# Turning the background modulation's partial sums by transposes, in the next unit's first tile

## The chip, the cores and the metric

The kernel runs on one core of one Trainium2 chip. The metric is the device time of one execution in microseconds (us), as the median of three runs.

## What is computed

Two layers of a diffusion-style transformer in float32, over 512 latent tokens and 256 context tokens of width 1024. Each layer is modulated by vectors that come from a conditioning vector `c` (and `c_ctx` for the context tokens):

```python
silu_c, silu_cc = silu(c), silu(c_ctx)
for l in range(2):
    mod  = split(silu_c  @ w_mod[l] + b_mod[l], 6)   # shift, scale, gate of the mixer; the same of the FFN
    modc = split(silu_cc @ w_mod[l] + b_mod[l], 6)
    u = modulate(rmsnorm(h, g_mix_pre[l]), mod[0], mod[1])
    y = token_mixers(u, uc, w_in[l], ...)            # four branches: window GQA, mLSTM, MLA, differential
    h = h + mod[2] * rmsnorm(y, g_mix_post[l])
    u = modulate(rmsnorm(h, g_ffn_pre[l]), mod[3], mod[4])
    h = h + mod[5] * rmsnorm(swiglu(u, w_gate_up[l], w_down[l]), g_ffn_post[l])
```

`w_mod[l]` is 1024 x 6144. It is this product, a row vector times a wide matrix, twice per column (once for `c`, once for `c_ctx`), that the change is about.

## The kernel before

**Phases and units.** The program is a list of phases (`plan()`): gemm phases, attention, mLSTM, and "close" phases that end a layer half. A gemm phase is a list of groups (`misc`, `b_v`, `d_k`, `up0`, ...), a group is a number of weight units, and a unit is 2048 columns of weights per partition, which make two output tiles (`j` = 0 and 1) of eight chunks `k` each. A product is made three times in split precision (high by high, low by high, high by low). With the context tokens a tile is two banks of 384 columns, so a unit is 96 matmuls; with the latent tokens alone it is one bank of 512 columns, and a unit is 48 matmuls.

**What each engine does for a unit.** SyncE loads the raw weights. ScalarE makes `w_hi` (line 1682), VectorE makes `w_lo` (line 2253, `split`), TensorE multiplies (`chunk_product`, line 1059), ScalarE or VectorE takes the tile out of PSUM. TensorE waits for `w_lo_done` at a unit's start. The instructions of each engine stand in one fixed order, so a wait holds up all that is behind it on that engine.

**The first unit after a seam.** After the opening and after a close phase the first group is `early`: its first unit's tiles are made while the phase before still ends. After a close phase one more tile is `ahead`: the first tile of the second unit has its first half of columns made inside the close, and `gemm_unit` makes only the other half (`ahead_part`, line 1071) before it goes on to tile `j` = 1.

**Background modulation.** The opening computes the first 8 of the 24 column units of layer 0's modulation. The other 40 (16 of layer 0, and 24 of layer 1) are computed one at a time beside the weight units of six gemm phases (`Background`): 7 beside `misc` of layer 0, 6 beside `d_k`, 11 beside `up0`, then 7 beside `misc` and 6 beside `d_k` of layer 1, and 3 beside `up0` of layer 1, one for every third unit there. For background unit `i`:

- SyncE loads 1 MB of `w_mod` (`load_back`) into one of two slots.
- VectorE (`back_sums`, lines 2509 and 2511) multiplies the eight chunks of 256 columns by the scalar `silu_c` of each partition and adds them up, for `c` and for `c_ctx`: 16 instructions. What is left is `part`, 128 partitions x 2 x 256, a partial sum in each partition. It does this ahead of the evictions of the same unit, right behind `split`; in an early unit it does it behind that unit's evictions.
- TensorE (`back_unit`, `part_product`, line 1041) adds over the partitions by four float32 products of `part` with a column of ones, each of which writes one column of PSUM bank 7. It does this for background unit `i` at the end of weight unit `i + 1`, behind that unit's last tile. The last one of a phase stands behind the last weight unit, together with the one before it.
- At the start of the next phase VectorE adds the bias to the columns of bank 7 (`modulation`, line 2532).

The phases `misc` and `d_k` end with a meeting of all engines, before mLSTM and before `prep_d`; `up0` runs on into the next gemm without one for TensorE.

Of the kernel before, what the change touches and what calls it, by code (L numbers as in the profile page):

```python
# [335 lines left out]
def build(nc, x, c, ctx_in, c_ctx, w_mod, b_mod, g_mix_pre, g_mix_post, g_ffn_pre, g_ffn_post, w_in, a_sink,  # L336
# [4 lines left out]
    with stack:  # L341
# [126 lines left out]
        back_summed, back_used, first_summed = sem("back_summed"), sem("back_used"), sem("first_summed")  # L468
# [291 lines left out]
        def _(sp):  # L760
# [5 lines left out]
            def load_back(bk, it, i):  # L766

                q = bk.b0 + i + 2 * bk.per * it
                if not isinstance(it, int) or q - bk.b0 >= 2:
                    sp.wait_ge(back_summed, q - 1)  # L770
# [152 lines left out]
        def _(pe):  # L923
# [55 lines left out]
            def summed_columns(at, pair):  # L979

                pe.wait_ge(first_summed, at + 1)
# [63 lines left out]
            def back_unit(bk, it, i):  # L1045
                pe.wait_ge(back_summed, bk.b0 + i + 1 + 2 * bk.per * it)
                at = 4 * bk.at(i + 2 * bk.per * it)[1] if isinstance(it, int) else 4 * (bk.first + i) + 8 * bk.per * it
                for j in range(2):
                    last = part_product(back_part(bk, (bk.b0 + i) % 2), j, at)
                last.then_inc(back_used, 1)  # L1050
# [277 lines left out]
            def gemm(groups, bk):  # L1328
# [10 lines left out]
                if bk is not None:  # L1339
                    for i in bk.rest(sum(g.n for g in groups) - 1):  # L1340
                        back_unit(bk, 0, i)
# [901 lines left out]
        def _(dve):  # L2243
# [12 lines left out]
            def gemm_unit(g, it, s, bk, at):  # L2256
# [5 lines left out]
                static = isinstance(it, int)  # L2262
                behind = bk.behind(at + s + (2 * it if static else 0)) if bk is not None else []
                if not first or not g.early:
                    for i in behind:
                        back_sums(bk, 0 if static else it, i,
                                  (lambda: prepare_b(g.layer, 3)) if g.name == "b_q" and first else None)
# [942 lines left out]
```

## Time and profile before

| | |
|---|---|
| Median of 3 runs | 3219.41 us (3219.18 to 3222.85) |
| Span of the profiled execution | 3218.7 us |
| TensorE busy with matmuls | 3126.4 us, 97% of the span |
| VectorE busy | 1670.8 us, 52% |
| ScalarE busy | 1160.2 us, 36% |
| Granted TensorE clock, mean | 0.998 |

The profiled execution gives a span from the first to the last instruction; the median of the runs is 0.7 us above it. PE is TensorE's matmul side and PEld its weight loads, DVE is VectorE, ACT is ScalarE, POOL is GpSimd. A name with a q at the end is an engine's sequencer. Every matmul stands behind one weight load, so a stretch without PEld rows is one in which TensorE stands still.

### The profile page before, as it was taken

The numbers are of one execution on the slowest core, as the hardware profiler recorded it, in microseconds if no ns is written. First come the engines' busy times: TensorE is split into PE (matmuls) and PEld (weight loads), VectorE is DVE, ScalarE is ACT, GpSimd is POOL, SyncE is SP. The second block draws the span as 40 slices with busy tenths as digits, with TensorE's granted clock in tenths as the row PEclk, the third lists the DMA queues.
The fourth block names the chain that finished last, engine by engine and source line by source line (L and its number), as shares of the span: only waits on it lengthen the run. The fifth ranks groups of instructions, "written<-read, shape, count | busy, mean of one in ns | idle before, by whom it ended". The sixth has DMA issues, their size and how long they took to land. (4 is left out here: it accounts for less than half of the span.)

```text
span 3218.7 us, 46159 instructions
## 1 busy us (share of the span) xinstructions
PE 3126.4 (97%) x18246; PEld 2823.1 (88%) x18246; DVE 1670.8 (52%) x3086; ACT 1160.2 (36%) x1961; POOL 229.4 (7%) x184
## 2 busy tenths in 40 slices
PE   8999999999999999999999999999999999899998
PEld 6999989998899789999999988878877887788887
DVE  5645355333356866753223575545444588564334
ACT  4233344333313544322212433334343236442323
POOL 1001100100021020000000010110100110100000
PEclk9999999999999999999999999999999999999999
DMA  8311410320151124531222552141321521443333
GB/s 287 120 42 65 133 44 17 128 66 27 65 178 53 40 79 138 164 114 55 74 65 58 155 164 86 62 136 40 105 66 40 177 79 40 141 147 97 106 87 103
DMA packets 353232, 309.33 MB, mean 96 GB/s; under 512 B 40638, under 2 KB 329356, under 8 KB 351756
## 3 DMA queue, kind: packets, MB, share of 16 engines
q1 hardware_dynamic: 331022, 240.65, 24.9%
q10 hardware_dynamic: 22014, 65.99, 5.6%
q8 instruction: 133, 2.18, 0.3%
q14 instruction: 63, 0.52, 0.1%
HBM read 272.89 MB, written 33.29 MB: 95 GB/s over the span
## 5 line engine op out<-in xcount | busy, mean ns | idle before, releaser
L1059 PE MATMUL ps<-u_hi,w_hi 128*128 128x384 f32 (+1 forms) x2040 | 588.8, 351 | 4.4 <-issue 3.0
L1059 PE MATMUL ps<-u_hi,w_lo 128*128 128x384 f32 (+1 forms) x2040 | 582.8, 348 | 0.0
L1059 PE MATMUL ps<-u_lo,w_hi 128*128 128x384 f32 (+1 forms) x2040 | 582.8, 348 | 0.0
L2253 DVE TENSOR_TENSOR w_lo<-w_raw,w_hi 128x2048 fp32r<-128x2048 f32 x129 | 298.2, 2312 | 348.1 <-ACT w_hi L1682 345.5
L1059 PEld LDWEIGHTS ps<-u_hi,w_hi 128*128 128x128 f32 x2040 | 369.2, 188 | 26.7 <-issue 7.3
L1059 PEld LDWEIGHTS ps<-u_hi,w_lo 128*128 128x128 f32 x2040 | 372.4, 188 | 18.6
L1059 PEld LDWEIGHTS ps<-u_lo,w_hi 128*128 128x128 f32 x2040 | 372.6, 188 | 17.9
L1418 PE MATMUL ps<-u_hi,w_hi 128*128 128x384 f32 (+1 forms) x816 | 306.3, 375 | 5.1 <-ACT space L2046 2.7
L1682 ACT ACTIVATE w_hi<-w_raw 128x2048 fp32r<-128x2048 f32 x129 | 246.1, 1908 | 150.2 <-issue 68.7
L1418 PE MATMUL ps<-u_hi,w_lo 128*128 128x384 f32 (+1 forms) x816 | 296.9, 364 | 0.2
L1418 PE MATMUL ps<-u_lo,w_hi 128*128 128x384 f32 (+1 forms) x816 | 294.1, 360 | 0.0
L2511 DVE SCALAR_TENSOR_TENSOR space<-space,silu_c 128x256 f32<-128x256 f32 x574 | 252.9, 482 | 10.4
L1736 ACT ACTIVATE space<-ps 128x768 f32<-128x768 f32 (+3 forms) x102 | 76.7, 752 | 494.6 <-PE ps L1059 486.9
L2774 DVE TENSOR_REDUCE mx<-ps 128x1 f32<-128x768 f32 (+3 forms) x200 | 156.3, 781 | 122.0 <-PE ps L1454 94.6
L1496 PEld LDWEIGHTS ps<-space 128*128 128x128 f32 x1472 | 178.2, 191 | 40.4 <-issue 15.2
L1496 PE MATMUL ps<-space 128*128 128x128 f32 (+1 forms) x1472 | 197.9, 280 | 6.9 <-DVE space L2816 3.0
L1418 PEld LDWEIGHTS ps<-u_hi,w_hi 128*128 128x128 f32 x816 | 154.1, 189 | 20.3 <-ACT space L2046 5.9
L2286 DVE TENSOR_TENSOR space<-space,ps 128x768 f32<-128x768 f32 (+1 forms) x44 | 36.1, 821 | 251.3 <-PE ps L1059 243.2
L1418 PEld LDWEIGHTS ps<-u_hi,w_lo 128*128 128x128 f32 x816 | 153.7, 188 | 10.0 <-issue 1.2
L1418 PEld LDWEIGHTS ps<-u_lo,w_hi 128*128 128x128 f32 x816 | 154.1, 189 | 8.0
L1719 ACT ACTIVATE hid_hi<-space 128x768 fp32r<-128x768 f32 (+3 forms) x44 | 32.5, 739 | 313.9 <-DVE space L2286 313.9
L1071 PE MATMUL ps<-u_hi,w_hi 128*128 128x384 f32 (+1 forms) x400 | 129.8, 324 | 12.4 <-POOL u_lo L3092 5.1
(308 smaller groups left out, 5195.8 us busy)
## 6 DMA issues: line engine op xcount, KB each, us to landing
w_raw<-in_w_in SPq DMA_DIRECT2D x288, 256.0 KB, 3.8
w_raw<-in_w_gate_up SPq DMA_DIRECT2D x176, 256.0 KB, 3.9
space<-in_w_mod SPq DMA_DIRECT2D x40, 1024.0 KB, 5.3
w_raw<-in_w_down SPq DMA_DIRECT2D x114, 192.0 KB, 2.9
w_raw<-in_w_branch SPq DMA_DIRECT2D x64, 256.0 KB, 3.5
w_raw<-in_w_out SPq DMA_DIRECT2D x48, 256.0 KB, 3.8
m_scratch<-space ACTq DMA_DIRECT2D x3, 3072.0 KB, 9.9
space<-m_scratch ACTq DMA_DIRECT2D x3, 3072.0 KB, 10.3
```

Source lines behind the costliest of these rows:

```text
L1059: last = nc.tensor.matmul(ps[:, 2 * (t % 2) + b, 0:a1 - a0], wv[w][:, k, j * P:(j + 1) * P], xx[:, k, a0:a1], start=(k == 0 and w == 0 and ...
L1071: last = nc.tensor.matmul(ps[:, bank, at:at + cols.stop - cols.start], wv[w][:, k, j * P:(j + 1) * P], xx[:, k, cols], start=(k == 0 and w ...
L1418: last = nc.tensor.matmul(ps[:, fill_bank, 0:cols.stop - cols.start], wv[w][:, k, j * P:(j + 1) * P], xx[:, k, cols], start=k == 0 and m = ...
L1496: last = nc.tensor.matmul(ps[:, 6, h * dv:(h + 1) * dv], pt_buf[i % 2][:, bi * P:(bi + 1) * P], v, start=bi == 0, stop=bi == len(keys) - 1)
L1682: A(w_hi[slot][:, :], w_raw[slot][:, :], ACT.Copy).then_inc(w_hi_done, 1)
L1719: A(hid_hi[:, kk, toks(g.lat)], space[:, 30 + s:31 + s, toks(g.lat)], ACT.Copy).then_inc(hid_hi_done, 1)
L1736: A(tile_at(dst_tile(g, it, s, j), g.lat), acc_of(g, it, s, j, t), ACT.Copy if g.kind == "copy" else ACT.Sigmoid, scale=HD ** -0.5 if g.na ...
L2253: V.tensor_tensor(w_lo[slot][:, :], w_raw[slot][:, :], w_hi[slot][:, :].bitcast(F32), ALU.subtract).then_inc(w_lo_done, 1)
L2286: V.tensor_tensor(tile_at(30 + s, g.lat), tile_at(30 + s, g.lat), acc(t % 2, g.lat), ALU.mult).then_inc(hid_ready, 1)
L2511: ins = V.scalar_tensor_tensor(part[:, sg], w, silu_c[:, k, sg:sg + 1], part[:, sg], ALU.mult, ALU.add)
L2774: own.did(V.reduce_max(mx[:, c4:c4 + 1], view, AX))
```

## The change

TensorE no longer adds over the partitions. It turns the 2 x 256 partial sums by four 128 x 128 transposes into the whole of bank 7, and VectorE adds them up along the free axis into `mod_t` (`back_add`). TensorE does its part for background unit `i` in weight unit `i + 1` as before, but in the middle of the first tile (before chunk 4 of 8); where that tile is the `ahead` one, before its remaining half. VectorE does `back_add` of unit `i - 1` right ahead of `back_sums` of unit `i`, and the last one at the end of the phase. One bank now serves all units, so TensorE also waits for the add before (`back_added`), and VectorE waits for the transposes (`back_turned`). The counter `first_summed` is merged into `back_summed`.

```diff
-            def back_unit(bk, it, i):
-                pe.wait_ge(back_summed, bk.b0 + i + 1 + 2 * bk.per * it)
-                at = 4 * bk.at(...)[1] ...
+            def back_unit(bk, i):
+
+                q, part = bk.b0 + i, back_part(bk, (bk.b0 + i) % 2)
+                pe.wait_ge(back_summed, len(MOD_DVE) + q + 1)
+                if q:
+                    pe.wait_ge(back_added, q)
                 for j in range(2):
-                    last = part_product(back_part(bk, (bk.b0 + i) % 2), j, at)
-                last.then_inc(back_used, 1)
+                    for sg in range(2):
+                        at = (2 * j + sg) * P
+                        last = nc.tensor.transpose(ps[:, 7, at:at + P], part[:, sg, j * P:(j + 1) * P], ident[:, :])
+                last.then_inc(back_turned, 1)
...
             def gemm_unit(g, it, s, bk, at):
+                behind = bk.behind(at + s + 2 * it - 1) if bk is not None and at + s + 2 * it else []
...
                         if ahead_tile(g, it, s, j):
+                            for i in behind:
+                                back_unit(bk, i)
                             ahead_part([g], 1, 0, KD)
                         for k in () if ahead_tile(g, it, s, j) else range(g.kc):
+                            if j == 0 and k == g.kc // 2:
+                                for i in behind:
+                                    back_unit(bk, i)
                             chunk_product(g, slot, t, j, k)
...
-                    if bk is not None and j == g.nt - 1:
-                        static = isinstance(it, int)
-                        before = at + s - 1 + (2 * it if static else 0)
-                        for i in bk.behind(before) if before >= 0 or not static else ():
-                            back_unit(bk, 0 if static else it, i)
...
-            def back_sums(bk, it, i, within=None):
-                q = bk.b0 + i + 2 * bk.per * it
-                if not isinstance(it, int) or q >= 2:
-                    dve.wait_ge(back_used, q - 1)
+            def back_sums(bk, i, within=None):
+                q = bk.b0 + i
+                if i:
+                    back_add(bk, i - 1)
                 dve.wait_ge(back_landed[slot], ...)
...
-            def modulation(ll, first, end, bank=7):
-                own.did(V.tensor_tensor(mod_t[:, ll, first:end],
-                                        ps[:, bank, 2 * first:2 * end].rearrange("p (f s) -> p f s", s=2),
+            def back_add(bk, i):
+
+                layer, unit = bk.at(i)
+                dve.wait_ge(back_turned, bk.b0 + i + 1)
+                V.reduce_sum(mod_t[:, layer, 2 * unit:2 * unit + 2, :].rearrange("p f s -> p (f s)"),
+                             ps[:, 7, :].rearrange("p (c n) -> p c n", n=P), AX).then_inc(back_added, 1)
+
+            def modulation(ll, first, end):
+                own.did(V.tensor_tensor(mod_t[:, ll, first:end], mod_t[:, ll, first:end],
                                         vec[:, ll, first:end].unsqueeze(2).to_broadcast([P, end - first, 2]), ALU.add))
...
                 if bk is not None:
+                    dve.wait_ge(back_added, bk.b0 + bk.end - bk.first)
                     for ll, first, end in bk.stretches():
                         modulation(ll, 2 * first, 2 * end)
...
+                    if bk is not None:
+                        back_add(bk, bk.end - bk.first - 1)
```

## Rows read from the trace of the kernel before

**Rows 1.** The page: busy time of each engine.

```profile
PE 3126.4 (97%) x18246; PEld 2823.1 (88%) x18246; DVE 1670.8 (52%) x3086; ACT 1160.2 (36%) x1961; POOL 229.4 (7%) x184
```

**Rows 2.** Groups of instructions, each shape apart: busy us, mean ns.

```profile
L1041 PEld LDWEIGHTS ps<-ones,space 128*128 128x128 f32 x328 | 41.2, 191 | 1.7 <-DVEq L2528 0.8 <-issue 0.4
...
L2928 DVE TENSOR_REDUCE b_max<-ps 128x4 f32<-128x512 f32 x20 | 13.6, 682 | 0.4 <-PE ps L1565 0.3
```

**Rows 3.** Timeline of PEld at one background unit's products (start us, us, what).

```profile
97.83 0.19 PEld L1059 LDWEIGHTS ps<-u_hi,w_lo 128*128 128x128 f32 x1
98.00 1.03 PEld L1041 LDWEIGHTS ps<-ones,space 128*128 128x128 f32 x8
98.95 0.30 PEld L1059 LDWEIGHTS ps<-u_hi,w_hi 128*128 128x128 f32 x2
```

**Rows 4.** Timeline of PEld at four transposes between matmuls of the same kind.

```profile
126.03 0.53 PEld L1397 LDWEIGHTS ps<-ident,space 128*128 128x128 f32 x4
126.53 0.30 PEld L1059 LDWEIGHTS ps<-u_hi,w_hi 128*128 128x128 f32 x2
```

**Rows 5.** Timeline of PEld, second unit of layer 1's misc phase into its third.

```profile
1899.23 0.97 PEld L1041 LDWEIGHTS ps<-ones,space 128*128 128x128 f32 x8 [0.19 <-DVEq L2528]
1901.62 0.31 PEld L1059 LDWEIGHTS ps<-u_hi,w_hi 128*128 128x128 f32 x2 [1.41 <-DVE w_lo L2253]
```

**Rows 6.** Timeline of PEld in the second unit of five background phases.

```profile
67.31 0.36 PEld L1059 LDWEIGHTS ps<-u_hi,w_hi 128*128 128x128 f32 x2
...
930.55 0.19 PEld L1059 LDWEIGHTS ps<-u_hi,w_hi 128*128 128x128 f32 x1
...
1306.50 0.19 PEld L1071 LDWEIGHTS ps<-u_hi,w_hi 128*128 128x128 f32 x1 [0.36 <-issue]
...
1885.94 0.19 PEld L1071 LDWEIGHTS ps<-u_hi,w_hi 128*128 128x128 f32 x1 [0.51 <-issue]
...
2555.83 0.19 PEld L1059 LDWEIGHTS ps<-u_hi,w_hi 128*128 128x128 f32 x1
```

**Rows 7.** Timeline of DVE: first background sums of the same five phases.

```profile
68.75 0.62 DVE L2509 TENSOR_SCALAR space<-space,silu_c 128x256 f32<-128x256 f32 x2 [6.55 <-DMA space<-in_w_mod]
69.40 6.38 DVE L2511 SCALAR_TENSOR_TENSOR space<-space,silu_c 128x256 f32<-128x256 f32 x14
...
928.56 6.38 DVE L2511 SCALAR_TENSOR_TENSOR space<-space,silu_c 128x256 f32<-128x256 f32 x14
...
1310.97 6.38 DVE L2511 SCALAR_TENSOR_TENSOR space<-space,silu_c 128x256 f32<-128x256 f32 x14
...
1892.74 6.38 DVE L2511 SCALAR_TENSOR_TENSOR space<-space,silu_c 128x256 f32<-128x256 f32 x14
...
2551.41 6.38 DVE L2511 SCALAR_TENSOR_TENSOR space<-space,silu_c 128x256 f32<-128x256 f32 x14
```

**Rows 8.** Timeline of PEld in layer 0's up0, middle of a unit's first tile.

```profile
1376.57 0.19 PEld L1059 LDWEIGHTS ps<-u_hi,w_hi 128*128 128x128 f32 x1
```

**Rows 9.** Timeline of DVE in the same unit: its background sums begin.

```profile
1377.77 0.61 DVE L2509 TENSOR_SCALAR space<-space,silu_c 128x256 f32<-128x256 f32 x2
```

**Rows 10.** Timeline of DVE, last background sums beside layer 1's d_k.

```profile
2622.25 6.38 DVE L2511 SCALAR_TENSOR_TENSOR space<-space,silu_c 128x256 f32<-128x256 f32 x14
```

**Rows 11.** Timeline of PEld at the same place, into prep_d.

```profile
2628.74 0.97 PEld L1041 LDWEIGHTS ps<-ones,space 128*128 128x128 f32 x8 [0.65 <-DVEq L2528]
2630.02 0.31 PEld L1397 LDWEIGHTS ps<-ident,space 128*128 128x128 f32 x3 [0.32 <-POOLq L539]
```

**Rows 12.** Timeline of PEld at the end of layer 0's d_k, into prep_d.

```profile
1013.16 1.92 PEld L1041 LDWEIGHTS ps<-ones,space 128*128 128x128 f32 x16
1015.40 0.20 PEld L1397 LDWEIGHTS ps<-ident,space 128*128 128x128 f32 x2 [0.32 <-POOLq L539]
```

**Rows 13.** Busy time by stretch (us), instructions, then PEclk, the granted clock, and DMA.

```profile
1901.80:1905.30 3.50, 3.50 (x12) 3.50 (x13) 3.36 (x10) 0.22 (x1) 0.00 (x0) 0.51 1.08 361
1905.30:1908.70 3.40, 3.40 (x22) 3.40 (x21) 3.15 (x9) 0.00 (x0) 0.00 (x0) 1.00 0.43 137
```

More of the change, by code:

```diff
@@ L467, in build @@
         back_landed = [sem(f"back_landed{i}") for i in range(2)]
-        back_summed, back_used, first_summed = sem("back_summed"), sem("back_used"), sem("first_summed")
+        back_summed, back_turned, back_added = sem("back_summed"), sem("back_turned"), sem("back_added")
         sum_step = sem("sum_step")
@@ L769, in load_back @@
                 if not isinstance(it, int) or q - bk.b0 >= 2:
-                    sp.wait_ge(back_summed, q - 1)
+                    sp.wait_ge(back_summed, len(MOD_DVE) + q - 1)
                 slot = (bk.b0 + i) % 2
@@ L979, in summed_columns @@
             def summed_columns(at, pair):
-                pe.wait_ge(first_summed, at + 1)
+                pe.wait_ge(back_summed, at + 1)
                 pe.wait_ge(pair_made, pair)
@@ L1043, in part_product @@
                 return last
-            def back_unit(bk, it, i):
-                pe.wait_ge(back_summed, bk.b0 + i + 1 + 2 * bk.per * it)
-                at = 4 * bk.at(i + 2 * bk.per * it)[1] if isinstance(it, int) else 4 * (bk.first + i) + 8 * bk.per * it
+            def back_unit(bk, i):
[3 more added lines that the diff above has]
+                    pe.wait_ge(back_added, q)
                 for j in range(2):
-                    last = part_product(back_part(bk, (bk.b0 + i) % 2), j, at)
-                last.then_inc(back_used, 1)
+                    for sg in range(2):
+                        at = (2 * j + sg) * P
+                        last = nc.tensor.transpose(ps[:, 7, at:at + P], part[:, sg, j * P:(j + 1) * P], ident[:, :])
+                last.then_inc(back_turned, 1)
             def chunk_product(g, slot, t, j, k):
@@ L1340, in gemm @@
                     for i in bk.rest(sum(g.n for g in groups) - 1):
-                        back_unit(bk, 0, i)
+                        back_unit(bk, i)
                 if groups[-1].name in SQUARED:
@@ L2261, in gemm_unit @@
                     split(g, it, s)
-                static = isinstance(it, int)
-                behind = bk.behind(at + s + (2 * it if static else 0)) if bk is not None else []
+                behind = bk.behind(at + s + 2 * it) if bk is not None else []
                 if not first or not g.early:
                     for i in behind:
-                        back_sums(bk, 0 if static else it, i,
-                                  (lambda: prepare_b(g.layer, 3)) if g.name == "b_q" and first else None)
+                        back_sums(bk, i, (lambda: prepare_b(g.layer, 3)) if g.name == "b_q" and first else None)
                 for j in range(g.nt):
@@ L2344, in gemm_unit @@
                     for i in behind:
-                        back_sums(bk, 0, i)
+                        back_sums(bk, i)
             def merged_low(k, lat):
@@ L2466, in sums @@
                     if end == KD:
-                        dve.sem_inc(first_summed, 1)
+                        dve.sem_inc(back_summed, 1)
                 for t in range(NT):
@@ L2514, in chunk_sums @@
                 dve.wait_ge(sum_step, 2 * KD * unit + 2 * ks[-1] + 2)
-            def back_sums(bk, it, i, within=None):
-                q = bk.b0 + i + 2 * bk.per * it
-                slot = (bk.b0 + i) % 2
-                if not isinstance(it, int) or q >= 2:
-                    dve.wait_ge(back_used, q - 1)
-                dve.wait_ge(back_landed[slot], 16 * ((bk.b0 + i) // 2 + 1) + 16 * bk.per * it)
+            def back_sums(bk, i, within=None):
+                q = bk.b0 + i
+                slot = q % 2
+                if i:
+                    back_add(bk, i - 1)
+                dve.wait_ge(back_landed[slot], 16 * (q // 2 + 1))
                 if within is not None:
@@ L3023, in _ @@
                     for i in bk.rest(sum(g.n for g in arg)) if bk is not None else ():
-                        back_sums(bk, 0, i)
+                        back_sums(bk, i)
+                    if bk is not None:
+                        back_add(bk, bk.end - bk.first - 1)
                 elif kind == "opening":
```

## The prediction, made before the changed kernel was run

> **What bounds the kernel now.** I read the page first. TensorE is busy with matmuls for 97% of the span [rows 1], and the chain that ended last is nearly all TensorE's. So time taken off TensorE's queue is gained one for one, a wait of TensorE is lost one for one, and VectorE's time costs only where TensorE waits for it. Next I read the groups of instructions for what each added and removed operation costs here. Then, since the change moves a wait, I laid TensorE's and VectorE's timelines beside each other in all six phases that carry background work. The question there is not what the work costs but when VectorE's partial sum is ready, and at what point of its queue TensorE will now ask for it. Last I read the granted clock by stretches, because the answer turned out to be "it will stand still".
>
> **What TensorE saves.** A float32 product with the column of ones leaves two weight loads in the trace: 328 for 164 products [rows 2]. The eight of one background unit push the next matmul from 98.00 to 98.95 us, 0.95 us [rows 3]. A float32 transpose leaves one load and one matmul, and four of them between the same kind of matmuls take from 126.03 to 126.53, 0.50 us [rows 4]. So each background unit gives back 0.45 us of TensorE's queue. I use this for 34 of the 40 units, 15.3 us. The six beside layer 1's `d_k` are costed apart.
>
> **What VectorE does more.** One reduction of 128 x 512 from PSUM to 128 x 4. Another line of the kernel does just this shape in 682 ns [rows 2], so 0.7 us with its wait. In a usual unit it is hidden. In a unit of `up0` the middle of the first tile is at 1376.57 [rows 8], the transposes would be done some 0.5 + 0.3 us later, at 1377.4, and VectorE comes to the sums at 1377.77 [rows 9]: no wait, and the sums end 0.7 us later, at about 1385.5, with the next taker in the next unit 17.5 us further on. If that cover were gone, each of the 11 units would cost up to 0.7 us.
>
> **Where it is not hidden: the first background unit of a phase.** Its old products stood at the end of the second weight unit, and now TensorE asks in the middle of that unit's first tile. Where that tile is the `ahead` one (layer 0's `up0`, layer 1's `misc`) it asks ahead of the whole rest of the unit. The first sums of a phase are late by themselves: VectorE waits for 1 MB of `w_mod` (6.55 us at 68.75, [rows 7]), and in an early unit it does them behind the evictions. Nothing in the change makes them earlier. TensorE executes in order, so all of the weight unit's matmuls stand behind the wait. With about 0.1 us for the semaphore:
>
> - layer 0 `misc`: sums end at 69.40 + 6.38 = 75.78 [rows 7], asked for at 67.31 [rows 6]: 8.6 us
> - layer 0 `d_k`: 934.94 against 930.55: 4.5 us
> - layer 0 `up0`: 1317.35 against 1306.50: 10.9 us
> - layer 1 `misc`: 1899.12 against 1885.94: 13.3 us
>
> Together 37.3 us. The second units of these phases are not late again, because the following sums run while TensorE is made up to them.
>
> **Layer 1 `misc` gives something back.** TensorE waited there 1.41 us for `w_lo` [rows 5], and right behind that it ran in a stretch granted 0.51 of the clock, the lower of its levels (1.2 against 2.4 GHz), with 12 matmuls where the next stretch of nearly the same length had 22 [rows 13]: ten matmuls at some 0.16 us, 1.6 us. When TensorE comes 11 us later, `w_lo` is there. Both go: 3.0 us.
>
> **Layer 1 `d_k` is bound by VectorE.** From its first sums at 2550.8 to the end of the last at 2622.25 + 6.38 = 2628.63 [rows 10] VectorE goes from sums to rotary work to `split` to sums without a pause, and TensorE already waits 0.65 us for the last of them [rows 11]. Five adds now stand in that chain: 5 x 0.7 = 3.5 us. Then the end: 0.1 + 0.50 + 0.28 (a transpose's own passage) + 0.68 (the last add) + 0.32 (the meeting) = 1.9 us, where 2628.63 to 2630.02 was 1.4. Together 4.0 us later, and the waits that TensorE has on the way (2.1 us at 2555.83 [rows 6, 7], about 3 us in the fifth unit) lie inside this.
>
> **The other ends.** `misc` of both layers and layer 0's `d_k` end with a meeting. There two units' products and the meeting take 1013.16 to 1015.40, 2.24 us [rows 12]. After the change it is 0.50 in mid-unit and then 0.50 + 0.28 + 0.68 + 0.32 = 1.78, in all 2.28: the 0.9 us of saving that I counted for two units isn't had, 0.94 us each, 2.8 us.
>
> **The clock behind a stand.** Behind a stand of 1.41 us the clock fell for a stretch that cost 1.6 us [rows 5, 13]. The four stands are 4.5 us and longer, so I take this price once for each: 6.4 us. The bounds are nothing and twice that, as no row shows a stand so long. The Trainium skill says in "TensorE: Matmul & The Clock Gate", Part 1, that the throttled state is the default and only activity lifts it. By that rule all four fall, with the same 6.4 us in the sum, and without it the sum would be 25.8 us; the row at 1901.80 agrees with it, at 0.51.
>
> **The sum.** -15.3 (products to transposes) + 37.3 (four stands) - 3.0 (waits and slow clock that go) + 4.0 (layer 1 `d_k`) + 2.8 (three ends) + 6.4 (clock) = +32.2 us. On the span of 3218.7 us this is 3250.9; the median of the runs is 0.7 us above the span, so 3252 us, 1.0% slower. Less than 0.2% (6.4 us) is what a measurement of this kernel can't tell from no change.
>
> **The rivals.**
>
> 1. *The stands cost only the lower clock's bound of nothing*, or part of them is taken back because TensorE finds ready what it waited for before: 3252 - 6.4 = 3245 us. For it: short idle stretches mostly left the clock at 1.00. Against it: these are several times longer.
> 2. *The clock stays low twice as long behind each stand*: 3252 + 6.4 = 3258 us. For it: a longer stand than any in the trace. Against it: the one stretch that I can read recovered by 1905.30 [rows 13].
> 3. *VectorE waits for the transposes in usual units*, as the margin is only 0.4 us [rows 8, 9]. Its sums, and after them the evictions behind them, then slide. In `up0` and the `misc` phases VectorE has some 3 us of slack per unit, so this costs nothing at first. If it piles up as in layer 1's `d_k`, also in layer 0's (five adds, 3.5 us, and waits of some 1 us in three units), it gives 3258 to 3260 us.
> 4. *The other side: faster.* The first sums are not late where TensorE asks. Of the 37.3 us only the first unit of each phase counts, so it decides whether the first `w_mod` load or VectorE's place for these sums comes earlier than before. If it were early by 13 us, only the saving, the ends and layer 1's `d_k` stay, -15.3 + 2.8 + 4.0 = -8.5: 3211 us. So the change is faster once the stands and their clock are under 8.5 us in total. Against it: neither the load's place in SyncE's queue nor the sums' place in VectorE's changes, so VectorE's rows at 68.75 to 1892.74 [rows 7] should stand still against the phase's start.
>
> **How the numbers follow.** Forecast 0.66, rival 1 0.12, rival 2 0.09, rival 3 0.08, rival 4 0.04, and 0.01 for no change within 0.2%. The stands are read to about 1 us; the clock gives 6.4 either way, the d_k phases 3 up. The range 3240 to 3262 us takes in rivals 1 to 3. Slower by over 0.2% has 0.95, within 0.2% 0.01, faster 0.04.
>
> **What would show it.** In the profile of the changed kernel: 160 transposes at some 275 ns in place of 320 loads with `ones`; 40 reductions of about 0.68 us; idle time of PEld ahead of the new transposes, released by VectorE's `back_summed`, of about 8.6, 4.5, 11 and 13 us at four places and 2 and 3 us in layer 1's `d_k`; the granted clock at about half behind each of the four; the layer 1 stretch at 1901.80 back at full clock. The prediction is wrong if those idle times are missing or if later phases run shorter than before and take them back.

## The result: 1.0% slower, and the profile after

| | before | after |
|---|---|---|
| median of the runs (four each), us | 3220.22 (3219.18 to 3222.85) | 3254.78 (3248.77 to 3257.46) |
| ratio, 95% interval | 1 | 1.0099 (1.0086 to 1.0111) |
| span of the profiled execution, us | 3218.7 | 3252.9 |
| mean granted clock | 0.998 | 0.991 |

The forecast was 3252 us and slower. By its own sum the span would be 3250.9 us; it is 3252.9.

First the page of the changed kernel, busy time of each engine, which answers to [rows 1].

```profile
PE 3120.3 (96%) x18086; PEld 2813.8 (87%) x18086; DVE 1690.2 (52%) x3126; ACT 1161.0 (36%) x1961; POOL 222.2 (7%) x184
```

Then its groups by line and shape: busy time, mean ns of one, idle time before them and its releaser. They answer to [rows 2].

```profile
L2538 DVE TENSOR_REDUCE mod_t<-ps 128x4 f32<-128x512 f32 x40 | 27.4, 685 | 17.4 <-PE ps L1054 17.4
...
L1054 PE MATMUL ps<-ident,space 128*128 128x128 f32 x160 | 26.1, 288 | 39.9 <-DVEq L2532 39.9
...
L1054 PEld LDWEIGHTS ps<-ident,space 128*128 128x128 f32 x160 | 20.6, 148 | 43.6 <-issue 24.9 <-DVEq L2532 16.9
```

Of the 328 loads with `ones` at line 1041, 320 are gone (the 8 left belong to the opening), 160 transposes stand in their place, and 43.6 us of idle time lie ahead of them. The waits of the engine show how few places that is (line waited for: us in total, times, the longest).

```profile
PEld ps L1054 <- issue: 24.9, 2, 13.4
...
PEld ps L1054 <- DVEq L2532: 16.9, 4, 8.7
```

Six waits hold 41.8 of the 43.6 us. "Issue" as the releaser says only that the profile found none: the two waits so marked end 0.28 us behind the end of VectorE's sums, as the timelines below show.

**The four stands.** A stand is a stretch in which TensorE waits ahead of a unit's transposes and does nothing. PEld's timeline of the changed kernel at the first transposes of five background phases, and last at the fourth ones of layer 1's `d_k` (it answers to [rows 6]). The column behind the instruction count is the idle time ahead.

```profile
66.80 0.36 PEld L1064 LDWEIGHTS ps<-u_hi,w_lo 128*128 128x128 f32 x2
...
75.84 0.71 PEld L1054 LDWEIGHTS ps<-ident,space 128*128 128x128 f32 x4 [8.68 <-DVEq L2532]
...
944.29 0.71 PEld L1054 LDWEIGHTS ps<-ident,space 128*128 128x128 f32 x4 [4.62 <-DVEq L2532]
...
1332.29 0.72 PEld L1054 LDWEIGHTS ps<-ident,space 128*128 128x128 f32 x4 [11.50 <-issue]
...
1922.62 0.71 PEld L1054 LDWEIGHTS ps<-ident,space 128*128 128x128 f32 x4 [13.42 <-issue]
...
2592.12 0.42 PEld L1054 LDWEIGHTS ps<-ident,space 128*128 128x128 f32 x4 [1.35 <-DVEq L2532]
...
2634.16 0.42 PEld L1054 LDWEIGHTS ps<-ident,space 128*128 128x128 f32 x4 [2.23 <-DVEq L2532]
```

VectorE's timeline of the changed kernel at three of these places (it answers to [rows 7]).

```profile
68.70 0.61 DVE L2512 TENSOR_SCALAR space<-space,silu_c 128x256 f32<-128x256 f32 x2 [6.70 <-DMA space<-in_w_mod]
69.35 6.38 DVE L2514 SCALAR_TENSOR_TENSOR space<-space,silu_c 128x256 f32<-128x256 f32 x14
...
1324.98 0.62 DVE L2512 TENSOR_SCALAR space<-space,silu_c 128x256 f32<-128x256 f32 x2 [0.84 <-DMA space<-in_w_mod]
1325.63 6.38 DVE L2514 SCALAR_TENSOR_TENSOR space<-space,silu_c 128x256 f32<-128x256 f32 x14
...
1915.08 7.26 DVE L2514 SCALAR_TENSOR_TENSOR space<-space,silu_c 128x256 f32<-128x256 f32 x14
```

Read the two together: the sums end at 69.35 + 6.38 = 75.73 us and the transposes start at 75.84; they end at 1332.01 and 1922.34, and the transposes start at 1332.29 and 1922.62. Between 67.16 and 75.84 us TensorE does nothing, although all its weights are there. The stands are 8.68, 4.62, 11.50 and 13.42 us, where 8.6, 4.5, 10.9 and 13.3 were forecast.

**The clock behind them.** Stretches of the changed kernel: us, busy time and instructions of PE, PEld, DVE, ACT and POOL, granted clock, DMA share and GB/s. They answer to [rows 13]. The first four take in the end of a stand and the matmuls behind it, as long as the clock is down; the last begins where it is back.

```profile
71.80:78.60 6.80, 2.76 (x10) 2.76 (x11) 6.52 (x11) 0.00 (x0) 0.00 (x0) 0.50 0.37 111
942.20:949.00 6.80, 4.70 (x16) 4.71 (x17) 6.51 (x12) 0.00 (x0) 0.00 (x0) 0.50 0.55 175
1324.50:1338.10 13.60, 5.78 (x20) 5.81 (x21) 12.62 (x26) 0.45 (x1) 0.00 (x0) 0.50 0.90 259
1911.60:1928.60 17.00, 5.95 (x20) 5.98 (x21) 13.67 (x26) 0.56 (x1) 1.27 (x1) 0.50 0.82 266
1928.70:1934.00 5.30, 5.30 (x34) 5.01 (x33) 4.77 (x13) 0.95 (x2) 0.00 (x0) 1.00 0.33 91
```

PE is busy for 2.8, 4.7, 5.8 and 6.0 us at half the clock, 19.2 us in all, so about 9.6 us are lost (an estimate: half of that busy time) where the prediction had 6.4. The Trainium skill says in "TensorE: Matmul & The Clock Gate", Part 1, that the throttled state is the default and that activity lifts it; the trace agrees, as the clock stands at 0.50 behind each of the four and is back at 1.00 only after some microseconds of matmuls.

**Where the time went, phase by phase.** For each background phase I took the start of a weight load at its seam and that of the one at the next phase's, in both timelines of PEld. In layer 0's `up0` and layer 1's `misc` the first is the last load ahead of the place where the changed kernel now stands.

| phase | before, us | after, us | longer by | forecast |
|---|---|---|---|---|
| layer 0 `misc` | 63.21 to 174.28 | 63.05 to 181.82 | 7.7 | 8.0 |
| layer 0 `d_k` | 909.79 to 1015.40 | 918.90 to 1029.33 | 4.8 | 4.3 |
| layer 0 `up0` | 1305.95 to 1478.95 | 1320.61 to 1502.68 | 9.1 | 7.6 |
| layer 1 `misc` | 1885.23 to 1984.95 | 1909.01 to 2019.96 | 11.2 | 9.7 |
| layer 1 `d_k` | 2535.07 to 2630.02 | 2570.00 to 2667.22 | 2.3 | 4.0 |
| layer 1 `up0` | 2850.98 to 2960.43 | 2886.98 to 2995.15 | -1.3 | -1.35 |

The forecast column is the sum's own terms, laid out by phase: its stand, 1.6 us of clock where there is one, less 0.45 us a unit, with the meeting's 0.94 us and layer 1's 3.0 us. The six phases hold 33.8 of the 34.2 us between the spans. The other 0.4 us are what is left of differences of both signs between the phases. The largest are 1.57 us more, where only the changed kernel has a short stretch at half the clock (at 437 us), and 1.20 us less, where only the kernel before has one (at 2762 us).

### The profile page after: what moved, and what is told of

It is laid out like the page before. It is cut to its first block, busy times and chain, and to the rows that moved or that the text cites. A ratio compares the mean times of both kernels' runs of the same rounds, so it can differ in the third digit from the quotient of the medians.

```text
span 3252.9 us, 45880 instructions
## 1 busy us (share of the span) xinstructions
PE 3120.3 (96%) x18086; PEld 2813.8 (87%) x18086; DVE 1690.2 (52%) x3126; ACT 1161.0 (36%) x1961; POOL 222.2 (7%) x184
## 4 chain that ended last, share of the span: by engine, by line
PE 49%; DVE 5%; ACT 2%; issue 2%; DMA 1%; POOL 0%; POOLq 0%; ACTq 0%; DVEq 0%
PE ps L1064 32%; PE ps L1423 5%; PE ps L1076 4%; PE ps L1501 2%; PE ps L1459 2%; DVE space L2514 1%; PE ps L1487 1%; DMA space<-in_w_mod 1%; PE ps L1453 1%; DVE w_lo L2258 1%; PE ps L1054 0%; PE ps L1642 0%; ACT w_hi L1687 0%; DMA space<-m_scratch 0%; DVE mx L2784 0%
```

## The experiments

Ten kernels, each beside runs of the kernel before on the same chip, whose medians were 3221.55, 3221.03 and 3220.46 us. "Longer" and "shorter" by phase are against the kernel before, measured as in the table above. Line numbers move by a few from kernel to kernel.

**1. The transposes and adds at the products' old place.** The transposes and adds stay, but TensorE asks at the old point; to leave VectorE the time, the add of a unit comes two sums later, and two adds stand at a phase's end.

```diff
...
-                            if j == 0 and k == g.kc // 2:
-                                for i in behind:
-                                    back_unit(bk, i)
...
+                    if j == g.nt - 1:
+                        for i in behind:
+                            back_unit(bk, i)
...
-                if i:
-                    back_add(bk, i - 1)
+                lag = 1 if bk.sparse else 2
+                if i >= lag:
+                    back_add(bk, i - lag)
...
+                        if not bk.sparse:
+                            back_add(bk, bk.end - bk.first - 2)
```

> Transposes and adds are kept, but they stand at the old place, at the end of the second weight unit; the add of background unit i - 2 stands ahead of the sums of i, and two adds stand at the end of a phase (beside layer 1's up0 nothing is delayed but the place). Theory (the four first stands and the clock behind them are the loss, and each unit's transposes save 0.45 us): 3220 - 40 x 0.45 = 3202, and at the three meetings the last two turns and adds stand one behind the other, some 2 us each more, so 3207 to 3212 us. Rival (the loss is in the transposes, the shared bank or VectorE's added work, wherever they stand): 3245 us or more.

3226.49 us (3221.95 to 3227.95), ratio 1.0013 (1.0004 to 1.0022). The four stands are gone, and with them 28 of the 34 us; but I had expected 3207 to 3212 us, a gain over before, and there is none. Layer 0's `misc` and `d_k` are 1.2 and 0.9 us shorter, layer 1's `misc` and `d_k` 0.7 and 1.0 us longer, and layer 0's `up0` is 2.6 us longer and runs on slowly behind. Its end, PEld's timeline of this kernel:

```profile
1472.03 0.53 PEld L1054 LDWEIGHTS ps<-ident,space 128*128 128x128 f32 x4
...
1479.08 0.71 PEld L1054 LDWEIGHTS ps<-ident,space 128*128 128x128 f32 x4 [6.51 <-issue]
```

and VectorE's timeline of this kernel at the same place:

```profile
1476.07 2.29 DVE L2256 TENSOR_TENSOR w_lo<-w_raw,w_hi 128x2048 fp32r<-128x2048 f32 x1 [0.84 <-ACT w_hi L1685]
1478.28 0.68 DVE L2537 TENSOR_REDUCE mod_t<-ps 128x4 f32<-128x512 f32 x1
1480.24 0.69 DVE L2537 TENSOR_REDUCE mod_t<-ps 128x4 f32<-128x512 f32 x1 [1.27 <-PE ps L1054]
```

There is one bank for the transposes, so the last unit's can't start before the last but one's are added up. That add, at 1478.28, stands behind evictions and a `split` in VectorE's order, and TensorE waits 6.51 us for it. Then the clock is down, as the stretch of this kernel shows (columns as above):

```profile
1475.10:1485.30 10.20, 5.93 (x19) 5.59 (x20) 4.60 (x9) 0.94 (x1) 0.00 (x0) 0.50 0.24 71
```

Read this as a wait of the same kind as the four stands, at the other end of the phase.

**2. The products at the new place.** The kernel before, with its products moved to the middle of the next unit's first tile and nothing else.

```diff
+                            if j == 0 and k == g.kc // 2:
+                                for i in behind:
+                                    back_unit(bk, 0, i)
...
-                        for i in bk.behind(before) if before >= 0 or not static else ():
-                            back_unit(bk, 0 if static else it, i)
```

> The kernel before with its products with ones, only moved to the new place in the middle of the first tile. Theory: the same stands as in the changed kernel (8.7, 4.6, 11.5 and 13.4 us idle) and the same slow clock, without the saving: 3255 + 40 x 0.45 - 3 for the three meetings, so 3265 to 3273 us. Rival (the place costs nothing by itself): 3220 us.

3265.91 us (3264.0 to 3267.12), ratio 1.0136 (1.0121 to 1.0152), inside what was expected. Its timeline of PEld in layer 0's `up0`:

```profile
1335.21 0.93 PEld L1041 LDWEIGHTS ps<-ones,space 128*128 128x128 f32 x4 [11.55 <-issue]
```

The move alone makes the stand, 11.55 against 11.50 us. With the products the kernel is 11 us slower than with transposes. Without layer 1's `d_k` the phases differ by 3.0, 2.1, 4.5, 1.3 and 1.5 us, 12.4 in all, and 15.3 - 2.8 = 12.5 is what the prediction's saving less its three meetings comes to. Phase by phase the differences are up to 0.9 us off the sum's terms; at the first and the fourth stand the clock is down for 10.2 and 13.7 us here, against 6.8 and 17.1 us in the changed kernel. So the two halves of the change pull in opposite directions: the move costs, and the transposes give back about what was counted for them.

**3. The four stands filled with work.** The changed kernel, with matmuls of no use (46, 24, 60 and 70 of 384 columns, into the bank that the transposes use) ahead of the wait in the first unit of four phases.

```diff
+WARM = {(0, 8): 46, (0, 15): 24, (0, 21): 60, (1, 8): 70}
...
+                if i == 0:
+                    for _ in range(WARM.get((bk.layer, bk.first), 0)):
+                        nc.tensor.matmul(ps[:, 7, 0:TOK // 2], u_hi[:, 0, 0:P], u_hi[:, 0, 0:TOK // 2],
+                                         start=True, stop=True)
```

> The changed kernel with 46, 24, 60 and 70 idle matmuls of 384 columns into bank 7 ahead of the wait of the first background unit of the four phases, of no use but to keep TensorE busy for most of the stand. Theory: the stands stay as long, but the clock stays at full behind them; in the changed kernel's profile it is low for about 19 us behind the four stands, half of it lost, so 9 us less: 3245 to 3248 us. Rival (the low clock costs nothing that counts): 3255 us.

3240.18 us (3238.21 to 3243.74), ratio 1.0062 (1.0048 to 1.0076): 14.6 us less than the changed kernel, more than expected. PEld's timeline of this kernel in the first phase:

```profile
67.46 7.99 PEld L1051 LDWEIGHTS ps<-u_hi 128*128 128x128 f32 x46
...
75.99 0.42 PEld L1059 LDWEIGHTS ps<-ident,space 128*128 128x128 f32 x4 [0.54 <-DVEq L2537]
```

and the stretch behind its third stand (columns as above):

```profile
1326.00:1332.00 6.00, 6.00 (x36) 6.00 (x37) 5.87 (x10) 0.81 (x1) 0.00 (x0) 1.00 0.89 263
```

TensorE still can't go on before the sums are done, at the same time as before, but it is busy meanwhile, and 36 matmuls run in 6.0 us where the changed kernel's stretch at half the clock had 20 in 5.78. The four phases are 1.5, 2.6, 3.0 and 2.7 us shorter than the changed kernel's, 9.7 us in all, which agrees with the 9.6 us of its windows. The other 5 us lie outside the four phases; this execution has no stretch at half the clock but in its last 6 us, while the changed one has three more short ones, at 437, 1836 and 2635 us. Why they are missing there too is not shown.

**4. Shorter first sums.** The first background unit of five phases sums up only 2 of its 8 chunks and leaves the other 6 out, so its partial sum is ready some 5.5 us earlier; the modulation that it leaves is incomplete.

```diff
+                elif i == 0 and not bk.sparse:
+                    chunk_sums(back_part(bk, slot), back_raw(bk, slot), len(MOD_DVE) + q, range(2))
+                    dve.sem_inc(sum_step, 2 * (KD - 2))
```

> The changed kernel, but the first background unit of five phases sums only 2 of its 8 chunks (6 chunks are left out), 12 instructions of 0.456 us less: 5.5 us. Theory (VectorE's end of these sums sets the stand): the stands fall from 8.7, 4.6, 11.5 and 13.4 to 3.2, 0, 6.0 and 7.9 us, 21 us less, layer 1's d_k another 1 us, and the clock up to 4 us: 3229 to 3234 us. Rival (something else that comes last, such as the add or the bank, releases TensorE): 3250 us or more.

3228.29 us (3223.21 to 3230.01), ratio 1.0017 (1.0008 to 1.0026), 0.7 us below the range expected. The stand in layer 0's `up0`, PEld's timeline of this kernel:

```profile
1314.60 0.71 PEld L1054 LDWEIGHTS ps<-ident,space 128*128 128x128 f32 x4 [6.11 <-issue]
```

The stands are 3.01, 0, 6.11 and 8.29 us, each 5.1 to 5.7 us less, or gone. That ties them to the end of the first sums.

**5. A small add.** The add reads one column of each 128, so the modulation that it leaves is incomplete. VectorE's adds then take 0.15 us each.

```diff
-                             ps[:, 7, :].rearrange("p (c n) -> p c n", n=P), AX).then_inc(back_added, 1)
+                             ps[:, 7, :].rearrange("p (c n) -> p c n", n=P)[:, :, 0:1], AX).then_inc(back_added, 1)
```

> The changed kernel, but VectorE's add reads one column of each 128 (it adds 4 numbers instead of 512; the modulation is not right), some 0.5 us less each. Beside layer 1's d_k the changed kernel moved what follows by 1.0 us, not by 4.0. Theory A (each add there fills time in which the first sum instruction, 1.65 us in place of 0.61, had been waiting beside a GpSimd operation): with a small add the first sum instructions go back to more than 1.04 us and that phase keeps its length within 1 us; elsewhere only the ends of three phases gain 0.5 us each: 1.5 to 3 us less than the changed kernel. Theory B (the adds lengthen VectorE's chain one for one): that phase shortens by 2.5 us, 4 to 5 us less in all.

3248.39 us (3246.09 to 3249.35), ratio 1.0084 (1.0069 to 1.01): 6.4 us less than the changed kernel in the median, more than either theory gave, so the total decides nothing. Layer 1's `d_k` alone is 2.6 us shorter than the changed kernel's (2565.38 to 2659.99). That is what the second theory gave for it (2.5 us), and not the first (the same length within 1 us). The other phases give 2.0 us together, and the rest lies outside them. So by its length the phase speaks for adds that cost their time; but at two of its adds the rows show what the first theory said. First the kernel before, a stretch of VectorE and one of GpSimd beside layer 1's `d_k`:

```profile
2588.20 3.38 POOL L3062 TENSOR_TENSOR space<-space 128x512 f32<-128x512 f32 x1 [1.47 <-DVEq L2727]
...
2590.35 1.64 DVE L2509 TENSOR_SCALAR space<-space,silu_c 128x256 f32<-128x256 f32 x2
```

Then the changed kernel:

```profile
2623.83 3.39 POOL L3075 TENSOR_TENSOR space<-space 128x512 f32<-128x512 f32 x1 [1.47 <-DVEq L2737]
...
2625.99 0.68 DVE L2538 TENSOR_REDUCE mod_t<-ps 128x4 f32<-128x512 f32 x1
2626.59 1.04 DVE L2512 TENSOR_SCALAR space<-space,silu_c 128x256 f32<-128x256 f32 x2
```

And this experiment:

```profile
2618.43 3.39 POOL L3075 TENSOR_TENSOR space<-space 128x512 f32<-128x512 f32 x1 [1.48 <-DVEq L2737]
...
2620.58 0.15 DVE L2538 TENSOR_REDUCE mod_t<-ps 128x4 f32<-128x4 f32 x1
2620.66 1.57 DVE L2512 TENSOR_SCALAR space<-space,silu_c 128x256 f32<-128x256 f32 x2
```

The pair that opens the sums takes 0.6 us elsewhere, and 1.64 us where GpSimd's operation is still under way; that one ends at 2591.58, and the sums' next rows start at 2592.03. In the changed kernel the add, which reads PSUM, runs into just this time at its usual 0.68 us, and the pair is down to 1.04. With the small add it is back at 1.57. In all three the pair ends 3.8 us behind the start of GpSimd's operation, so at this place the add costs next to nothing. This is the third add; the same happens once more, at the fourth (2641.60). Of the 2.6 us, some 0.6 are not VectorE's: at the phase's end the changed kernel's last transposes come 0.75 us behind the last sums (2664.87 to 2665.62), behind a wait of 2.23 us and a stretch at half the clock, and here, with no such stretch in the phase, 0.11 us behind (2658.92 to 2659.03). The Trainium skill says in "SBUF — State Buffer", Who interferes with whom, that `tensor_scalar` can take the port pair that VectorE and GpSimd share, that the one that comes first holds it for its whole instruction while the other is blocked, and that `tensor_reduce` never contends for it on trn2; the rows agree, 1.64 and 1.57 us for the pair against 0.68 for the add.

**6. As 1, but the last but one's transposes earlier.** They move from the end of the last unit to the middle of its second tile, and their add stands right behind the last sums.

```diff
+                            if j == g.nt - 1 and k == g.kc // 2:
+                                for i in near_end:
+                                    back_unit(bk, i)
...
+                if not bk.sparse and i == bk.end - bk.first - 1:
+                    back_add(bk, i - 1)
```

> All turns at the old place as in the first experiment, but the last but one of each phase stands in the middle of the last unit's second tile, and its add right behind the last sums. The first experiment stood still 8.4 us at the end of layer 0's up0, where TensorE's last turn waited for an add that stood behind VectorE's evictions and a split. Theory (that order was the cause): this goes, with the clock behind it 10 us, and at the other ends 1 us each: 9 to 13 us less than the first experiment, 0.996 to 0.998 of the kernel before. Rival (the single bank makes TensorE wait for VectorE wherever the turns stand): no faster than the first experiment, 1.001.

3212.57 us (3211.87 to 3215.03), ratio 0.9974 (0.9964 to 0.9985): 0.26% under the kernel before and faster than experiment 1, as expected. PEld's timeline of this kernel at the end of layer 0's `up0`:

```profile
1471.26 0.53 PEld L1054 LDWEIGHTS ps<-ident,space 128*128 128x128 f32 x4
1472.26 0.30 PEld L1064 LDWEIGHTS ps<-hid_hi,w_hi 128*128 128x128 f32 x2 [0.47 <-issue]
```

Experiment 1's wait is gone (6.51 us in PEld's row; the expectation calls it 8.4). The phases are 2.2, 1.9, 4.4 and 0.6 us shorter than before, layer 1's `up0` 1.3 us, and layer 1's `d_k` is 2.1 us longer, with a last wait of 3.25 us at 2622.49 for VectorE.

**7 and 8. Only the first unit late.** In 7 the changed kernel turns the first unit of four phases at the old place and all the others at the new one. In 8 the first add of layer 0's `misc` and `d_k` stands behind the second sums besides.

```diff
+                late = behind == [0] and (bk.layer, bk.first) in FIRST_LATE
...
+                    if late and j == g.nt - 1:
+                        back_unit(bk, 0)
```

```diff
+                behind_sums = i == 1 and (bk.layer, bk.first) in ((0, 8), (0, 15))
-                if i:
+                if i and not behind_sums:
                     back_add(bk, i - 1)
...
+                if behind_sums:
+                    back_add(bk, 0)
```

> The changed kernel in all but the first background unit of four phases (all but layer 1's d_k and up0), whose transposes stand at the end of the second weight unit. VectorE's add of it stays ahead of the second sums. Theory (the first units' place is the whole loss): the stands of 8.7, 4.6, 11.5 and 13.4 us go; in layer 0's misc and d_k VectorE now waits for the turn and the second sums are late by about 3.5 us each. 3213 to 3222 us, 0.998 to 1.000 of before. Rival (the next unit takes the stand over): 3235 us or more.

> As the kernel with the first units late, and in layer 0's misc and d_k the first add stands behind the second sums, so that VectorE doesn't wait. Theory: the 3.5 us in each of these two phases go too; by the phases -2 (misc), -2 (d_k), -5 (up0), -1 (misc of layer 1), +1 (its d_k), -1 (its up0): 10 us under the kernel before, 0.996 to 0.998. Rival: TensorE waits for the bank in the third weight unit instead, and it is no better than the one with the add ahead.

7: 3229.46 us (3228.29 to 3233.22), ratio 1.0027 (1.0018 to 1.0036). 8: 3221.55 us (3219.02 to 3223.58), ratio 0.9999 (0.999 to 1.0008). Both missed what was expected, on the slow side. PEld's timeline of 7, layer 0's `misc`:

```profile
80.19 0.53 PEld L1055 LDWEIGHTS ps<-ident,space 128*128 128x128 f32 x4
...
88.74 0.42 PEld L1055 LDWEIGHTS ps<-ident,space 128*128 128x128 f32 x4 [3.93 <-DVEq L2536]
```

and VectorE's timeline of 7 there:

```profile
81.00 0.69 DVE L2542 TENSOR_REDUCE mod_t<-ps 128x4 f32<-128x512 f32 x1 [3.18 <-PE ps L1055]
81.61 0.60 DVE L2516 TENSOR_SCALAR space<-space,silu_c 128x256 f32<-128x256 f32 x2
82.25 6.38 DVE L2518 SCALAR_TENSOR_TENSOR space<-space,silu_c 128x256 f32<-128x256 f32 x14
```

The stand has moved on by a unit: 3.93, 3.93, 3.48 and 3.46 us at the second transposes of the four phases. VectorE now waits 3.18 us for the first transposes with its second sums behind that wait. In 8 this is cured in `misc` and `d_k`, which are 1.6 and 1.9 us shorter than before, while layer 0's `up0` keeps a wait of 3.53 us and layer 1's `misc` one of 3.48 us, with which it is 3.6 us longer than before. So in these two phases the second partial sum is late as well, once TensorE isn't held up for the first.

**9. As 6, with all transposes but the last in the middle of the second tile.**

```diff
-                near_end = [i for i in behind if not bk.sparse and i == bk.end - bk.first - 2]
+                near_end = [i for i in behind if not bk.sparse and i <= bk.end - bk.first - 2]
```

> As the fastest version so far (all turns at the old place but the last two of a phase), but all turns stand in the middle of the second tile of the next weight unit, 4 us ahead of its end. Theory (a stand is what VectorE's first sums are late against the place at which TensorE asks): with the sums ready 8.7, 4.6, 11.5 and 13.4 us behind the changed kernel's place, and the new place 8.3 to 8.9 us behind it, no stand in layer 0's misc and d_k, 3.2 us in its up0 and 4.5 us in layer 1's misc, with the clock behind them 1 to 3 us: 3220 to 3225 us. Rival (any place inside a unit costs the same as the first tile's middle): 3240 us or more.

3216.27 us (3213.34 to 3220.69 in ten of eleven runs; the other took 6063.88 us, for which nothing here gives a cause), ratio 0.9988 (0.9979 to 0.9997), better than expected, and within the 0.2% that can't be told from no change. It was said to have no stand in layer 0's `misc`; 1.01 us are left there. In layer 0's `up0` and layer 1's `misc` the stands are shorter than expected (3.2 and 4.5 us). PEld's timeline of this kernel:

```profile
1314.96 0.42 PEld L1054 LDWEIGHTS ps<-ident,space 128*128 128x128 f32 x4 [2.74 <-DVEq L2535]
...
1894.40 0.72 PEld L1054 LDWEIGHTS ps<-ident,space 128*128 128x128 f32 x4 [4.09 <-DVEq L2535]
```

Experiment 6 asks at the end of that tile. Against it the median is 3.7 us higher, on another chip and with intervals that overlap, but the phases say the same: they are 1.0, 0.0, 2.3 and 1.6 us longer than 6's, and layer 1's `d_k` is 0.4 us shorter.

**10. As 6, with the products kept in layer 1's `d_k`.** There VectorE was taken to be the bound, so the adds are taken off it and TensorE keeps its products.

```diff
+def by_product(bk):
+    return (bk.layer, bk.first) == (1, 15)
...
+                if by_product(bk):
+                    pe.wait_ge(back_summed, len(MOD_DVE) + bk.b0 + i + 1)
...
+                    for j in range(2):
+                        last = part_product(back_part(bk, (bk.b0 + i) % 2), j, 4 * bk.at(i)[1], 7)
+                    last.then_inc(back_turned, 1)
+                    return
```

> As the fastest version so far, but layer 1's d_k keeps the products with ones of the kernel before. There VectorE is the bound, and in that version this phase is 1.9 us longer than before, with TensorE waiting 1.3 and 3.3 us at its end for the adds. Theory: that phase is again as long as before, 2 us less: 3210 to 3211 us. Rival (those waits only show up elsewhere): 3212.5 us.

3210.70 us (3205.69 to 3211.05), ratio 0.9965 (0.9952 to 0.9979), as expected. The phase is 0.1 us shorter than before instead of 2.1 us longer, and the others are within 0.3 us of 6's. This has the lowest median of all kernels here, 0.35% under the kernel before. Its interval overlaps 6's, so that it beats 6 rests on the phase's length, 2.2 us less, and not on the total.

## Why the prediction came out

**The bound.** TensorE's order of work sets the end, and its waits are lost nearly one for one. Experiment 2 shows it: with nothing moved but the point at which TensorE asks, the kernel is 44.4 us slower than before. Experiment 1, which also moves the adds, gives 28 of the 34 us back. These carry the point better than the chain on the page before, which the prediction leaned on: followed back, it covers 18% of the span, 15% of it TensorE's.

**The saving.** The group of transposes takes 148 ns a load and 288 ns a matmul. Four of them take 0.50 us in a usual unit. PEld's timeline of the changed kernel:

```profile
94.82 0.53 PEld L1054 LDWEIGHTS ps<-ident,space 128*128 128x128 f32 x4
95.32 0.30 PEld L1064 LDWEIGHTS ps<-u_hi,w_hi 128*128 128x128 f32 x2
```

That is the price of [rows 4] to the last digit. Layer 1's `up0`, which has nothing but the saving, is 1.3 us shorter, with 1.35 us in the sum. Experiment 2 gives the whole outside layer 1's `d_k`, 12.4 us where the sum has 12.5.

**The add.** 685 ns, with 0.7 us forecast. In usual units it is hidden: rival 3, in which VectorE's waits pile up, did not come about. VectorE waits for transposes at four places only, the last add of both `misc` and both `d_k` phases (5.41, 5.07, 5.41 and 1.56 us), and at none in a usual unit. Layer 0's `d_k` is longer by 4.8 us where the sum had 4.3, and not by 3 us more.

**The four stands.** 8.68, 4.62, 11.50 and 13.42 us where 8.6, 4.5, 10.9 and 13.3 were read. The prediction took TensorE's asking and VectorE's sums from two timelines of one execution and added 0.1 us. In layer 0's `up0` it read the asking 0.37 us too late. It took the row at 1306.50, which has a wait of its own ahead of it, while the transposes stand in front of that wait. PEld's timeline of the kernel before and, behind it, of the changed kernel:

```profile
1305.95 0.19 PEld L1071 LDWEIGHTS ps<-u_hi,w_lo 128*128 128x128 f32 x1
...
1320.61 0.19 PEld L1076 LDWEIGHTS ps<-u_hi,w_lo 128*128 128x128 f32 x1
```

The sums end 11.40 us behind this load in both (1317.35 and 1332.01); TensorE asks 0.18 us behind it and not 0.55. The other 0.18 us are between the end of the sums and the transposes, 0.28 us where 0.1 was put. In layer 1's `misc` the asking was read too late in the same way, by 0.52 us, and there the sums end 0.56 us earlier against the phase's start than before, so the good agreement of this stand is in part luck.

**A reason that was wrong.** "The second units of these phases are not late again, because the following sums run while TensorE is made up to them." They were not late, but only since TensorE had been held up by the first stand. Experiment 7 took the first stand away and got 3.5 to 3.9 us at the second (in layer 0's `misc` and `d_k` that came from VectorE's own wait for the first transposes, as experiment 8, which takes it away, has 0.72 us and nothing there; in the other two phases it stays, 3.53 and 3.48 us). I had read the margin of a usual unit, deep in the phase, and given it to the second one. It made no difference to the number, but it did to what I expected of 7.

**The clock: mis-sized.** The term was "I take this price once for each: 6.4 us". It measured 9.6 us from the changed kernel's windows, and 9.7 us by experiment 3. One wait of 1.41 us had given 1.6 us; four longer ones gave about 1.4, 2.4, 2.9 and 3.0 us. The measured size lies half of the way from the forecast's 6.4 us to rival 2's 12.8.

**What layer 1's `misc` gives back.** The term was 3.0 us. Between the stand and 1950 us PEld's only other wait is 0.26 us, so the 1.41 us for `w_lo` are gone. The only stretch at half the clock there is the one behind the stand. With its clock at 3.0 us instead of 1.6 the phase's sum would be 11.1 us; it measured 11.2.

**Layer 1's `d_k`: mis-sized the other way.** The term was 4.0 us and the phase is 2.3 us longer. Five adds at 0.7 us were all put on VectorE's chain. From the phase's first sums to the start of the last the chain took 70.2 us before (2551.41 to 2621.60) and takes 71.6 us now (2585.63 to 2657.25), 1.4 us more instead of some 2.8 for the four adds that lie in it. The rows in between add up: each of the four adds moves what follows by 0.60 us (2.4), two of the pairs behind them are down from some 1.64 to 1.04 us (-1.2), and in the third unit the blocked pair is gone (-1.0) but VectorE waits 0.74 us for `w_hi` and its `split` takes 0.6 us longer. Experiment 5's rows show the mechanism at the two pairs. It does not settle the rest, as there the phase gave back 2.6 us, more than this account leaves for the adds. In experiment 2, with no adds, the phase is already 1.45 us longer than before, so a part of the 2.3 us comes with the earlier place. TensorE's waits on the way are 1.35 and 2.23 us, where 2.1 and some 3 were forecast, and behind the second the clock is at half for a short stretch (2635 to 2639 us), which the sum had not counted. How much each of these makes up is left open.

**The sum.** The clock's 3.2 us too little and the stands' 0.9 us (0.6 of them in `up0`) stood against the 1.7 us too much in layer 1's `d_k`. The forecast landed near the median partly by luck, because these errors are of opposite signs.

**The ends.** Rival 4 is out: against the phase's start the first sums end within 0.2 us of where they did in three of the four phases, and 0.56 us earlier in layer 1's `misc`, where 13 us would have been needed. And rival 1, no price for the clock, is out by experiment 3.

## What to carry to other kernels

When work is moved between in-order engines, lay the producer's timeline against the consumer's new asking point in every phase by itself, and look at the first and the last unit of a phase before the usual ones: here they held nearly all of the loss, while the saving of the usual units came out as it was read. Where two engines take turns over one buffer, a shift at one end moves the wait to the next unit or to the other end; the two kernels that were faster by more than 0.2% (experiments 6 and 10) keep the old place for all units but the last but one, and give that one a place and an add of its own. An add that relieves TensorE was worth having where VectorE waits for TensorE; in the one phase where TensorE waits for VectorE, leaving it out gave 2.2 us.

## What the runs showed of the hardware

- Behind waits of 4.6 to 13.4 us the clock did not come back after a fixed amount of work: the matmuls ran at half for 2.8, 4.7, 5.8 and 6.0 us. With matmuls of no use in the same gaps, it stayed at 1.00. In layer 1's `d_k` a wait of 2.23 us was followed by a short stretch at half the clock (2635 to 2639 us), and one of 1.35 us was not.
- Besides these, single short stretches at half the clock stand at other places in the two profiled executions: at 1813 and 2762 us in the kernel before, at 437 and 1836 us in the changed one. Where only one of the two has one, that stretch of the program is 1.2 to 1.6 us longer in it. Whether they make the runs differ is not shown; the changed kernel's four runs lie 8.7 us apart, the 21 of the kernel before beside the first experiments 8.0 us.
- A pair of small VectorE instructions between SBUF buffers took 1.64 us instead of 0.6 beside a GpSimd operation of 3.4 us, while a reduction that reads PSUM was not slowed at the same place, at 0.68 us. That operation itself takes 1.3 us elsewhere, and 3.4 us where it starts some 0.05 us behind a `split` of 2.29 us.
